# Adding the squares of x on two engines, and reading the skewed bias rows behind them

## What was changed

Columns 0 to 511 of each square are added to SSX by GpSimd, columns 512 to 1,057 by VectorE. GpSimd adds tiles 1 and 2, writes the bias rows to DRAM, adds tiles 3 to 7, and then reads the skewed rows. ScalarE waits for both adders before it uses a buffer of squares again, and TensorE before it sums SSX.

```diff
+SUMS = 512
...
+            def sums_of(k):
+                pool.wait_ge(x_sq, k + 1)
+                if k >= 2:
+                    pool.wait_ge(pool_ok, k - 1)
+                pool.tensor_tensor(SSX[:, 0:SUMS], SSX[:, 0:SUMS], SQX[k % 2][:, 0:SUMS], ALU.add).then_inc(pool_ok, 1)
+
+            sums_of(1)
+            sums_of(2)
             pool.wait_ge(tables_ok, 1)
             pool.dma_start(bD, BVEC[:, :]).then_inc(bias_io, 16)
+            for k in range(3, KT):
+                sums_of(k)
             pool.wait_ge(bias_io, 16)
             pool.dma_start(BIAST[:, :, :], bass.AP(tensor=bD.tensor, offset=1,
...
                 if k >= 3:
                     act.wait_ge(x_ssq, k - 2)
+                    act.wait_ge(pool_ok, k - 2)
                 act.activation(SQX[k % 2][:, :] if k else SSX[:, :], X[:, k, :], ACT.Square, scale=D ** -0.5).then_inc(x_sq, 1)
...
-                    dve.tensor_tensor(SSX[:, :], SSX[:, :], SQX[k % 2][:, :], ALU.add).then_inc(x_ssq, 1)
+                    dve.tensor_tensor(SSX[:, SUMS:XC], SSX[:, SUMS:XC], SQX[k % 2][:, SUMS:XC], ALU.add).then_inc(x_ssq, 1)
...
             pe.wait_ge(x_ssq, KT - 1)
+            pe.wait_ge(pool_ok, KT - 1)
             pe.wait_ge(memset_ok, 2)
```

More of the change, by code:

```diff
@@ L389, in _ @@
             sp.dma_start(io["y"][:, LAST[0], :], H[:, LAST[0], :]).then_inc(y_out, 16)
-            sp.wait_ge(pool_ok, 2)
+            sp.wait_ge(pool_ok, KT + 1)
             sp.dma_start(io["y"][:, LAST[2], :], H[:, LAST[2], :]).then_inc(y_out, 16)
@@ L467, in _ @@
             pool.tensor_tensor(TT[:, LAST[2], :], Y[:, LAST[2], :], across(RN[:, :], 2), ALU.mult).then_inc(pool_ok, 1)
-            pool.wait_ge(pool_ok, 1)
+            pool.wait_ge(pool_ok, KT)
             pool.tensor_tensor(H[:, LAST[2], :], H[:, LAST[2], :], TT[:, LAST[2], :], ALU.add).then_inc(pool_ok, 1)
```

## The program it belongs to

```python
def rms_norm(x, g):
    xf = x.astype(jnp.float32)
    y = xf * lax.rsqrt(jnp.mean(xf * xf, axis=-1, keepdims=True) + RMS_EPS)
    return (y * g.astype(jnp.float32)).astype(x.dtype)

xn = rms_norm(h, n_mix_pre)
u = xn @ w_in                     # q | k | v | glu_a | glu_g
...
logits = s.astype(jnp.float32) * ATT_SCALE + bias[None, None]   # bias: by distance, skewed rows
```

## The kernel as it stood

| | |
|---|---|
| time, median of 3 runs | 426.45 us (426.38 to 427.7) |
| profiled execution, its own time | 426.08 us |
| span of cores 0 to 7 in it | 423.5, 416.6, 417.6, 420.7, 421.4, 412.9, 423.8, 412.9 us |
| granted TensorE clock, mean by core | 0.989 to 0.998 |
| busy: TensorE matmuls, VectorE, ScalarE, GpSimd | 94%, 42%, 24%, 12% of the span |
| chain that ended last, by engine | PE 87%, DMA 5%, DVE 4%, ACT 3%, issue 1% |
| skewed read of the bias rows, issue to landing | 9.7 us (512 KB) |

### Its profile

The page is one execution under the profiler, slowest core; times in us unless marked ns, Lnnn a source line. Parts: engine busy times, 40 slices in busy tenths (PEclk is TensorE's granted clock), DMA queues, the critical chain, the costliest instruction groups (busy, mean ns, idle before and its releaser), DMA issues.

```text
span 423.5 us, 6621 instructions; the slowest of 8 cores (412.9 to 423.8 us)
## 1 busy us (share of the span) xinstructions
PE 396.0 (94%) x2873; PEld 359.8 (85%) x2873; DVE 176.5 (42%) x404; ACT 100.5 (24%) x179; POOL 50.8 (12%) x57
## 2 busy tenths in 40 slices
PE   2499999999999999999999989898999999999993
PEld 2388999999978887767799979687999999999993
DVE  0008979398489313645502381505631211111104
ACT  0125771010200115715354030431130000020000
POOL 1000000100279830160001000000000000000001
PEclk9979999999999999999999999999999999999999
DMA  7999950800350440749999956328589988998001
GB/s 156 253 312 336 344 205 1 299 0 2 101 190 22 126 123 2 260 170 321 330 355 341 368 176 252 116 93 303 180 265 292 292 293 289 296 298 287 2 0 51
DMA packets 15145, 85.74 MB, mean 202 GB/s; under 512 B 2111, under 2 KB 2771, under 8 KB 6412
## 3 DMA queue, kind: packets, MB, share of 16 engines
q1 hardware_dynamic: 11088, 70.94, 49.5%
q0 software_dynamic: 2928, 12.84, 9.3%
q10 hardware_dynamic: 1100, 1.55, 1.7%
HBM read 83.56 MB, written 1.74 MB: 201 GB/s over the span
## 4 chain that ended last, share of the span: by engine, by line
PE 87%; DMA 5%; DVE 4%; ACT 3%; issue 1%; ACTq 0%; DVEq 0%
PE PS L1549 18%; PE PS L1563 9%; PE PS L1420 9%; PE PS L1179 5%; PE PS L1319 5%; DMA RAW<-in_weights 5%; PE PS L1202 4%; PE PS L1147 4%; PE PS L1149 4%; PE PS L1148 4%; PE PS L1302 4%; PE PS L1304 4%; PE PS L1303 3%; PE PS L1262 2%; PE PS L1211 2%; PE PS L1334 1%
## 5 line engine op out<-in xcount | busy, mean ns | idle before, releaser
L1549 PE MATMUL PS<-HX,RAW 128*128 128x132 f32 x704 | 80.4, 277 | 1.8 <-DVE HX L1024 1.6
L1549 PEld LDWEIGHTS PS<-HX,RAW 128*128 128x128 f32 x704 | 79.6, 190 | 2.5 <-issue 1.7
L1420 PE MATMUL PS<-HX,RAW 128*128 128x132 f32 x384 | 44.5, 277 | 1.2 <-DVE HX L1008 0.8
L1420 PEld LDWEIGHTS PS<-HX,RAW 128*128 128x128 f32 x384 | 43.7, 190 | 2.1 <-issue 2.0
L1563 PE MATMUL PS<-HID,RAW 128*128 128x132 f32 x352 | 39.8, 276 | 0.0
L1563 PEld LDWEIGHTS PS<-HID,RAW 128*128 128x128 f32 x352 | 39.7, 190 | 0.0
L831 DVE SCALAR_TENSOR_TENSOR CY<-GLU,VECS,CY 128x162 f32<-128x162 f32 x120 | 36.1, 378 | 0.0
L1147 PE MATMUL PS<-XLH,WH 128*128 128x344 f32 x96 | 31.6, 329 | 0.0
L435 POOL DMA_INDIRECT RAW<-in_cache_k,IDX x16 | 30.3, 1894 | 4.9 <-issue 4.9
L1149 PE MATMUL PS<-XLH,WL 128*128 128x344 f32 x96 | 30.8, 321 | 0.0
L1148 PE MATMUL PS<-XLH,WH 128*128 128x344 f32 x96 | 30.8, 321 | 0.0
(11 more groups left out here) (261 smaller groups left out, 524.6 us busy)
## 6 DMA issues: line engine op xcount, KB each, us to landing
RAW<-in_weights SPq DMA_DIRECT2D x62, 1024.0 KB, 5.6
X<-in_x SPq DMA_DIRECT2D x8, 529.0 KB, 25.9
RAW<-in_weights ACTq DMA_DIRECT2D x4, 256.0 KB, 10.5
MR<-in_mem SPq DMA_DIRECT2D x4, 256.0 KB, 9.3
CMK<-in_cache_mem_k POOLq DMA_DIRECT2D x1, 1024.0 KB, 25.7
CMV<-in_cache_mem_v POOLq DMA_DIRECT2D x1, 1024.0 KB, 28.8
H<-in_own POOLq DMA_DIRECT2D x1, 528.0 KB, 23.8
BIAST<-bias_rows POOLq DMA_DIRECT2D x1, 512.0 KB, 9.7
```

The source lines that it names most:

```text
L1420: x = pe.matmul(PS[:, (0 if a else 4) + n, 0:TOK], w[:, cols], HX[:, k, :], start=(i % 2 == 0 and j == 0), stop=(i % 2 == 1 and j == 3))
L1549: x = pe.matmul(PS[:, GU_BANK[f % 4] + n, 0:TOK], w[:, cols], HX[:, k, :], start=(k == 0), stop=(k == KT - 1))
```

## Forecast, written ahead of the run

TensorE was taken to bound the stage in which the squares are added; VectorE's some 3 us would only become slack, so the sum was 0 us and the forecast 426.4 us, between 425.2 and 427.6.

## Measured

New time over old: 1.0063, so slower.

The changed kernel took 430.83 us (median of 11 runs), the kernel before 427.7 us on the same chips (median of 11). The ratio is 1.0063 with a 95% interval of 1.0042 to 1.0084: slower by 0.63%, which is 2.7 us of 427.7 (1.8 to 3.6 us by the interval). The ratio is taken over the fast runs alone (one run of each kernel, 442.95 us before and 442.76 after, was in a slower state), so it is not the quotient of the two medians. The forecast was 426.4 us, no change.

A forecast was written before the change was run, and what follows sets the result against it.

The forecast's parts named there:

- TensorE sets the end in this stage: Stage adding the squares: TensorE bounds it, head 0's keys running without a gap from 49.19 us to the sums at 60.75.
- the bias read could move: Bias read goes out near 57 us instead of 48.4, lands near 67; its first reader starts at 121.9.
- GpSimd's adds would end in time: GpSimd's add, estimated at 1.8 us, ends near 57 us behind the last square, ahead of the sums at 60.75.
- Core 7's wait of 0.6 us: Only core 7 waits for VectorE's low part, 0.6 us in two waits; 11 us short of longest, gaining it moves nothing.
- The step that failed is the second: VectorE's adds: 512 of 1,058 columns off each, about 0.6 us; over the last five, VectorE finishes some 3 us earlier.
- The second half of the step: TensorE waits for none of VectorE's adding, so the slack grows and the end stays.
- The way to a slower kernel that the prediction named: GpSimd and VectorE slow each other over five tiles, low parts reach TensorE late, about 428.5 us; chance of slower 0.12.

## Review

### Why the prediction was wrong

That TensorE sets the end in this stage, and that it runs through the keys of head 0 without a gap, was right for the kernel before. That the bias read could move was right: issued at 60.06 us on the slowest core, it landed 4.4 us later (9.7 were reckoned with) and was wanted at 125.1, and with it alone moved the kernel took 458.73 us against 459.03 on the same chip. That GpSimd's adds would end in time was right as well: the last ended at 60.11 us, and TensorE read the sums at 63.96; the add itself took 1.27 us alone, where 1.8 were estimated. Core 7's wait of 0.6 us was left out because that core ended 11 us before the longest, which held for that one execution only: in the profile after the change core 7 is the slowest. The range, up to 427.6 us, was narrow besides: the kernel before itself took 427.7 when it was timed again beside the changed one.

The step that failed is the second: shortening VectorE's adds by about 0.6 us each was taken to let VectorE finish some 3 us earlier, and what GpSimd's adds do to VectorE's work at the same time stood in the sum at nothing, without a reason. The add became shorter by 1.25 - 0.72 = 0.53 us, but GpSimd's add of 512 columns holds VectorE off for up to 1.11 us when they meet, which is more than was taken from it. **The main cause is that GpSimd's and VectorE's adds do not run side by side: each of VectorE's adds that met one of GpSimd's took 1.82 us in place of 0.72, and VectorE's period per tile went from 2.84 to 3.41 us.** The adds meet in tiles 4, 5 and 6 on all eight cores, because ScalarE squares a tile as soon as VectorE has added the one two before it; the square is ready 1.1 us later, while VectorE makes a low part, GpSimd waits for that to end, and goes ahead of the add that VectorE issues next.

It was not the adds alone. On the slowest core, until the last tile's low part, seven of VectorE's instructions were held: the row indices by 1.02 us, a low part by 0.80, two instructions of one column by 1.08 and 0.97, and three adds by 1.11, 1.10 and 1.09. That is 7.2 us against 6 x 0.53 = 3.2 us saved. VectorE took 28.1 us from its first copy to the end of the last low part, against 25.2 on the longest core before: 2.9 us more, and not 4.0, as it had 0.9 us of idle time there before and none after.

The second half of the step, that TensorE waits for none of this, held only as long as VectorE got no slower. The last low part was 0.8 us ahead of TensorE before; with some 3 us lost it came late, and TensorE waited 1.38 and 1.73 us for the last two tiles. The stretch from the first key matmul to the sums grew from 11.7 to 14.1 us in the mean of the cores, which is 2.4 us of the measured 2.7 (1.8 to 3.6 by its interval).

The way to a slower kernel that the prediction named was this one, with a chance of 0.12: GpSimd and VectorE slow each other and the low parts come late. It had VectorE losing over 1 us more a tile than the add saves, and the kernel some 2 us; the middle tiles lost 0.57 us net, and the rest came from one low part and three short instructions ahead of them. In the sum itself GpSimd's add was costed by its own duration and asked only whether it would end in time, not what it would do to VectorE's work beside it.

The runs that settle it: with GpSimd adding only 8 columns, and every wait of the change kept, VectorE's add was back at 0.72 us, its period was 2.31, TensorE waited for no low part, and the time was that of the kernel before (458.71 against 459.03 us on one chip, 465.91 against 465.98 on another; the changed kernel was not timed on these two chips, so the rows carry this more than the times). With VectorE doing all the adding and GpSimd adding 512 columns of scratch at the same moments, VectorE's add went from 1.25 to 2.34 us and the kernel from 459.03 to 464.24 us. With GpSimd filling scratch with zeros at those moments in place of adding, VectorE's add stayed at 1.25. So neither the extra waits nor the handing over of data is needed for the loss, and GpSimd's add is enough for it.

The Trainium skill, page "SBUF — State Buffer", section "Who interferes with whom", says that a VectorE instruction with two inputs in SBUF contends with a GpSimd instruction that reads SBUF, and not with one that only writes it; section "SBUF: two separate sides" adds that whichever starts first keeps the shared ports for the whole instruction while the other fully blocks. The traces here agree: beside a GpSimd add VectorE's add took 1.09 us more (2.34 against 1.25) and ended 1.12 us after GpSimd's, nearly all of its own 1.25; beside a GpSimd memset it took no more (1.25).

### What to carry to other kernels

Before an elementwise sum is split between GpSimd and VectorE, ask whether VectorE's part and its neighbours read two operands from SBUF at that time; if so, expect the parts to run one after the other, as they did here, where the split saved nothing and cost GpSimd's lower speed (1.27 us for 512 columns where VectorE saved 0.53). Slack that one engine has in a trace lasts only as long as the other keeps its pace: here VectorE was 0.8 us ahead of TensorE, and it fell behind by 2.9 us. GpSimd's memset, which only writes, ran beside the same adds at no cost to them.

### What the hardware showed that was not expected

- Short instructions pay as much as long ones: an instruction of one column went from 0.15 to 1.23 us behind one GpSimd add, as if it waited for the rest of that add and not for a share of its own length.
- It goes both ways. When GpSimd was first, a low part of VectorE took 2.30 us instead of 1.32; when VectorE was first (a low part at 46.17, 1.32 us long), GpSimd's add took 1.57 instead of 1.27. Both on core 1 of the changed kernel (the 1.27 is the add that held the 2.30 up), GpSimd's rows first:

```profile
26.40 1.27 POOL L415 TENSOR_TENSOR SSX<-SSX,SQX 128x512 f32<-128x512 f32 x1 [15.17 <-ACT SQX L499]
...
47.08 1.57 POOL L415 TENSOR_TENSOR SSX<-SSX,SQX 128x512 f32<-128x512 f32 x1 [1.84 <-ACT SQX L499]
```

```profile
26.48 2.30 DVE L752 SCALAR_TENSOR_TENSOR XLH<-X,VECS,XLH 128x1058 fp32r<-128x1058 f32 x1
28.71 1.24 DVE L778 TENSOR_SCALAR IDX<-PTAB,CONST 128x16 int32<-128x16 int32 x1
...
46.17 1.32 DVE L752 SCALAR_TENSOR_TENSOR XLH<-X,VECS,XLH 128x1058 fp32r<-128x1058 f32 x1
```

- An instruction with one tensor input was held as well: the row indices (L778, 16 columns and a scalar per partition) took 1.25 us on the slowest core where the kernel before took 0.23. Which property of it makes it wait was not tried.
